# A hybrid encoder's mixer norm, moved into the block of its output projection and done 128 tokens at a time

**Profile.** The page is one execution under the profiler, slowest core; times in us unless marked ns, Lnnn a source line. Parts: engine busy times, 40 slices in busy tenths (PEclk is TensorE's granted clock), DMA queues, the critical chain, the costliest instruction groups (busy, mean ns, idle before and its releaser), DMA issues. The chain is left out here.

```text
span 1854.9 us, 20297 instructions
## 1 busy us (share of the span) xinstructions
PE 1663.2 (90%) x7907; PEld 923.9 (50%) x7907; DVE 575.6 (31%) x1670; ACT 415.1 (22%) x1063; POOL 70.9 (4%) x61
## 2 busy tenths in 40 slices
PE   6897698999989898999989899998899869899996
PEld 5787674333337544333337433332688766433332
DVE  0576633111121523111123311111258563311113
ACT  1574132101012422110110201100367412211111
POOL 1001100000000000000000000000001100000000
PEclk9998899999999999999999999999999889999998
DMA  8703159999996237999998699998660235899995
GB/s 215 205 18 85 32 205 342 371 393 397 392 383 234 109 114 298 393 398 393 392 355 309 219 365 393 398 393 299 171 172 27 74 103 203 322 393 397 394 392 198
DMA packets 276571, 507.62 MB, mean 274 GB/s; under 512 B 29785, under 2 KB 98761, under 8 KB 276474
## 3 DMA queue, kind: packets, MB, share of 16 engines
q1 hardware_dynamic: 271258, 487.41, 72.7%
q0 software_dynamic: 5216, 18.88, 2.6%
HBM read 495.73 MB, written 10.52 MB: 273 GB/s over the span
## 5 line engine op out<-in xcount | busy, mean ns | idle before, releaser
L614 PE MATMUL bank<-WGU,SC 128*64 128x512 f32 x1536 | 339.2, 594 | 2.7 <-ACT SC L666 2.7
L614 PEld LDWEIGHTS bank<-WGU,SC 128*64 128x64 f32 x1536 | 107.6, 137 | 211.0 <-issue 207.5
L648 PE MATMUL bank<-WD,SC 128*64 128x512 f32 x640 | 148.7, 597 | 17.3 <-ACT SC L675 12.4
L722 DVE COPY XT<-bank 64x512 f32<-64x512 f32 x128 | 88.1, 688 | 227.8 <-PE bank L648 226.9
L671 ACT ACTIVATE SC<-bank 128x256 f32<-128x256 f32 x64 | 24.5, 383 | 472.7 <-PE bank L614 472.7
L614 PE MATMUL bank<-M,SC 128*64 128x512 f32 x512 | 120.7, 624 | 8.8 <-DMA M<-moe_w_up 8.8
L659 PE MATMUL bank<-XT,SC 128*128 128x512 f32 x256 | 117.9, 603 | 5.9 <-DVE XT L722 5.9
L716 DVE TENSOR_TENSOR SC<-SC,bank 128x256 f32<-128x256 f32 x64 | 26.6, 416 | 279.2 <-ACT SC L671 279.2
L1538 PE MATMUL bank<-XT,WGU 128*128 128x256 f32 x384 | 91.8, 398 | 11.7 <-ACT WGU L1930 11.7
L1538 PE MATMUL bank<-XT,M 128*128 128x256 f32 x384 | 89.5, 393 | 13.7 <-PEq L154 10.1
L648 PE MATMUL bank<-M,SC 128*64 128x512 f32 x384 | 89.7, 598 | 9.3 <-ACT SC L675 9.3
(11 more groups left out here) (251 smaller groups left out, 2042.0 us busy)
## 6 DMA issues: line engine op xcount, KB each, us to landing
WGU<-moe_w_gate SPq DMA_DIRECT2D x96, 1024.0 KB, 14.5
WGU<-moe_w_up SPq DMA_DIRECT2D x96, 1024.0 KB, 14.3
WD<-moe_w_down SPq DMA_DIRECT2D x40, 2048.0 KB, 16.8
M<-moe_w_down SPq DMA_DIRECT2D x24, 2048.0 KB, 18.7
M<-moe_w_gate SPq DMA_DIRECT2D x32, 1024.0 KB, 15.9
M<-moe_w_up SPq DMA_DIRECT2D x32, 1024.0 KB, 15.4
M<-a_w_in SPq DMA_DIRECT2D x24, 512.0 KB, 6.1
WGU<-a_w_in SPq DMA_DIRECT2D x24, 512.0 KB, 6.6
```

The lines of the kernel that those rows point to most:

```text
L614: last = k.nc.tensor.matmul(k.bank[6][64 * c:64 * c + 64, :], self.T["XG"][:, kk, 64 * b:64 * b + 64], weights[:, kk, :, 256 * c:256 * c + ...
L648: last = k.nc.tensor.matmul(k.bank[7][64 * c:64 * c + 64, :], self.T["HT"][:, f % 2, f // 2, :], weights[:, f, 512 * c:512 * c + 512], sta ...
L722: last = self.k.nc.vector.tensor_copy(self.T["Y"][64 * b:64 * b + 64, 512 * c:512 * c + 512], self.k.bank[7][64 * c:64 * c + 64, :])
```

**Old kernel.**

| what | value |
|---|---|
| median of 3 runs | 1861.0 us (1857.45 to 1863.79) |
| the profiled execution's own time | 1857.06 us |
| its span, mean granted TensorE clock | 1854.9 us, 0.964 |
| busy PE / DVE / ACT | 90% / 31% / 22% |
| TensorE's idle time before expert matmuls L614 (from `M`) until a DMA | 8.8 us in all |
| 700 to 960 us (layer 1 from norm through experts): PE busy, DMA share, rate | 242.72 of 260 us, 1.00, 378 GB/s |
| layer 0: last projection matmul L1894, sigmoid L451 | 272.63 + 20.77 us, 306.69 us |
| layer 1: clock matmuls L259 of `keep_clock(6)` | x12 in 5.39 us |
| VectorE's addition of the shift to `X`, L325 | mean 1225 ns |

**Reference program.**

```python
def reference(x, ...):
    for i in range(DEPTH):                                   # DEPTH = 4
        if kind == 0:   h = gated_deltanet_mixer(x, ...)     # each ends in  o @ w_out
        elif kind == 1: h = windowed_gqa_mixer(x, ...)
        else:           h = multiscale_pool_mixer(x, ...)
        x = _layer_norm(DEEPNORM_ALPHA * x + h, ln_g[i, 0], ln_b[i, 0])
        f = grouped_moe(x, router_w, router_b, moe_w_gate[i], moe_w_up[i], moe_w_down[i])
        x = _layer_norm(DEEPNORM_ALPHA * x + f, ln_g[i, 1], ln_b[i, 1])

def _layer_norm(x, g, b):
    mu = mean(x, -1); xc = x - mu; var = mean(xc * xc, -1)
    return xc * rsqrt(var + LN_EPS) * g + b

# in grouped_moe: scores = sigmoid(x @ router_w); two experts of one group per token
```

**Modification.** The block `norm` after each mixer goes away; the one after the experts stays. Its work is put into the mixer's last block. `out_done` rises when the first token block is projected, when the first half of the second is, and at the end. VectorE starts on the first token block at the first of these. TensorE puts the first block's eight transposes (`norm_turn`) between the two halves of the second block's matmuls. Each token block's scaling is shared: ScalarE takes the lower 512 values, VectorE the upper. The first block is copied to `XT` by ScalarE alone; of the second, VectorE copies four chunks and ScalarE four. The router's matmuls go by token block, with two clock matmuls between in place of six ahead. The sigmoid's table is loaded ahead of the second block's copies. The load queue issues the third expert's weights behind the projection's last matmul, now inside this block.

```diff
+def norm_turn(k, pe, t):
+    s = norm_parts(k)
+    pe.wait_ge(s["xn_ready"].h, s["xn_ready"].at(2 * t + 2))
+    for c in range(NC):
+        last = k.nc.tensor.transpose(k.bank[4 + c // 2][:, (c % 2) * SEQ + t * P:(c % 2) * SEQ + t * P + P],
+                                     k.SC[:, t * D + c * P:t * D + c * P + P], k.ident)
+    last.then_inc(s["ln_turned"].h, 1)
...
+def norm_router(k, pe, t):
+    s = norm_parts(k)
+    for c in range(NC):
+        if t == 0:
+            pe.wait_ge(s["ln_xt_ready"].h, s["ln_xt_ready"].at(c + 1))
+        elif c < 4:
+            pe.wait_ge(s["xt_second_low"].h, s["xt_second_low"].at(c + 1))
+        else:
+            pe.wait_ge(s["xt_second_high"].h, s["xt_second_high"].at(c - 3))
+        k.nc.tensor.matmul(k.bank[t][:, 0:NE], k.XT[:, c, t * P:(t + 1) * P], k.RW[:, c, :], start=(c == 0), stop=(c == NC - 1))
...
+def norm_tail_pe(k, pe, layer):
+    if layer == 0:
+        pe.wait_ge(k.sem("router_loaded").h, 32)
+    norm_router(k, pe, 0)
+    keep_clock(k, 2)
+    norm_turn(k, pe, 1)
+    norm_router(k, pe, 1)
...
+def norm_tail_act(k, act, layer):
+    nc, s = k.nc, norm_parts(k)
+    mv, rstd = k.small[:, 24:28], k.small[:, 28:30]
+    for t in range(NT):
+        act.wait_ge(s["var_ready"].h, s["var_ready"].at(t + 1))
+        nc.scalar.activation(rstd[:, t:t + 1], mv[:, 2 * t + 1:2 * t + 2], ACT.Sqrt).then_inc(s["sqrt_done"].h, 1)
+        act.wait_ge(s["ln_scale_ready"].h, s["ln_scale_ready"].at(t + 1))
+        nc.scalar.activation(k.SC[:, t * D:t * D + HALF], k.bank[2 * t][:, :], ACT.Identity, bias=k.small[:, 12 * t:12 * t + 1],
+                             scale=rstd[:, t:t + 1]).then_inc(s["xn_ready"].h, 1)
+        if t == 1:
+            warm_table(k, ACT.Sigmoid)
+        act.wait_ge(s["ln_turned"].h, s["ln_turned"].at(t + 1))
+        for c in range(4 * t, NC):
+            nc.scalar.activation(k.XT[:, c, t * P:(t + 1) * P], k.bank[4 + c // 2][:, (c % 2) * SEQ + t * P:(c % 2) * SEQ + t * P + P],
+                                 ACT.Identity, bias=norm_column(k, layer, 1, c), scale=norm_column(k, layer, 0, c)) \
+                .then_inc(s["ln_xt_ready" if t == 0 else "xt_second_high"].h, 1)
...
+def norm_tail_dve(k, dve, layer):
+    nc, s = k.nc, norm_parts(k)
+    mv, rstd = k.small[:, 24:28], k.small[:, 28:30]
+    gain, shift = k.LN[:, 0:D], k.LN[:, D:2 * D]
+    chain = s["ln_chain"]
+    n = [0]
+    def link(ins):
+        n[0] += 1
+        ins.then_inc(chain.h, 1)
+        dve.wait_ge(chain.h, chain.at(n[0]))
+    for t in range(NT):
+        stats = k.small[:, 12 * t:12 * t + 12]
+        dve.wait_ge(s["out_done"].h, s["out_done"].at(t + 1))
+        nc.vector.bn_stats(stats[:, 0:6], k.bank[2 * t][:, :]).then_inc(chain.h, 1)
+        n[0] += 1
+        if t == 1:
+            dve.wait_ge(s["out_done"].h, s["out_done"].at(3))
+        link(nc.vector.bn_stats(stats[:, 6:12], k.bank[2 * t + 1][:, :]))
+        link(nc.vector.bn_aggr(mv[:, 2 * t:2 * t + 2], stats))
+        nc.vector.tensor_scalar_add(mv[:, 2 * t + 1:2 * t + 2], mv[:, 2 * t + 1:2 * t + 2], LN_EPS).then_inc(s["var_ready"].h, 1)
+        dve.wait_ge(s["sqrt_done"].h, s["sqrt_done"].at(t + 1))
+        link(nc.vector.reciprocal(rstd[:, t:t + 1], rstd[:, t:t + 1]))
+        nc.vector.scalar_tensor_tensor(stats[:, 0:1], mv[:, 2 * t:2 * t + 1], -1.0, rstd[:, t:t + 1], ALU.mult, ALU.mult) \
+            .then_inc(s["ln_scale_ready"].h, 1)
+        nc.vector.tensor_scalar(k.SC[:, t * D + HALF:t * D + D], k.bank[2 * t + 1][:, :], mv[:, 2 * t:2 * t + 1],
+                                rstd[:, t:t + 1], ALU.subtract, ALU.mult).then_inc(s["xn_ready"].h, 1)
+        if t == 0:
+            dve.wait_ge(s["ln_loaded"].h, s["ln_loaded"].at(32))
+        dve.wait_ge(s["xn_ready"].h, s["xn_ready"].at(2 * t + 2))
+        link(nc.vector.tensor_tensor(k.X[:, t, :], k.SC[:, t * D:t * D + D], gain, ALU.mult))
+        if t == 1:
+            dve.wait_ge(s["ln_turned"].h, s["ln_turned"].at(2))
+            for c in range(4):
+                nc.vector.tensor_scalar(k.XT[:, c, P:2 * P], k.bank[4 + c // 2][:, (c % 2) * SEQ + P:(c % 2) * SEQ + 2 * P],
+                                        norm_column(k, layer, 0, c), norm_column(k, layer, 1, c), ALU.mult, ALU.add) \
+                    .then_inc(s["xt_second_low"].h, 1)
+        nc.vector.tensor_tensor(k.X[:, t, :], k.X[:, t, :], shift, ALU.add).then_inc(s["x_ready"].h, 1)
+    chain.close(n[0])
...
@@ project_out @@
 def project_out(k, pe, w_loaded, WO):
 
     nc = k.nc
+    out_done = k.sem("out_done")
     residual(k)
     pe.wait_ge(w_loaded.h, w_loaded.at(16))
     for t in range(NT):
@@ -391,7 +506,10 @@
                 last = nc.tensor.matmul(k.bank[2 * t + h][:, :], k.XT[:, c, t * P:(t + 1) * P],
                                         WO[:, c, h * HALF:(h + 1) * HALF], start=False, stop=(c == NC - 1),
                                         skip_group_check=True)
-    return last
+            if t == 1 or h == 1:
+                last.then_inc(out_done.h, 1)
+            if t == 1 and h == 0:
+                norm_turn(k, pe, 0)
...
-def project_and_close(k, WO, w_loaded, layer, loads):
-
+def project_and_norm(k, WO, w_loaded, layer, loads):
+    out_done = k.sem("out_done")
     with k.nc.Block() as block:
         @block.sync
         def _(sp):
             load_norm(k, sp, layer, 0)
             loads(sp)
+            sp.wait_ge(out_done.h, out_done.at(3))
+            prefetch_third(k, sp, layer)
 
         @block.tensor
         def _(pe):
             project_out(k, pe, w_loaded, WO)
+            norm_tail_pe(k, pe, layer)
+        @block.scalar
+        def _(act):
+            warm_table(k, ACT.Sqrt)
+            norm_tail_act(k, act, layer)
+        @block.vector
+        def _(dve):
+            norm_tail_dve(k, dve, layer)
+        norm_close(k)
...
@@ gdn_heads @@
             for b in range(2):
                 load_down(k, sp, layer, 2 + b, third_buffers(k)[1][b], k.sem(f"third_wd_loaded{b}"))
+            sp.wait_ge(out_done.h, out_done.at(3))
+            load_gate_up(k, sp, layer, 2, third_buffers(k)[0], gate_up_loaded(k, "third_"))
...
-                        nc.tensor.matmul(k.bank[2 * t + h][:, :], k.XT[:, c, t * P:(t + 1) * P],
-                                         k.M[:, 1024 * c + h * HALF:1024 * c + (h + 1) * HALF],
-                                         start=False, stop=(c == NC - 1), skip_group_check=True)
+                        last = nc.tensor.matmul(k.bank[2 * t + h][:, :], k.XT[:, c, t * P:(t + 1) * P],
+                                                k.M[:, 1024 * c + h * HALF:1024 * c + (h + 1) * HALF],
+                                                start=False, stop=(c == NC - 1), skip_group_check=True)
+                    if half == 1 and (t == 1 or h == 1):
+                        last.then_inc(out_done.h, 1)
+                    if half == 1 and t == 1 and h == 0:
+                        norm_turn(k, pe, 0)
...
             project_out_half(0, 1)
             project_out_half(1, 1)
+            norm_tail_pe(k, pe, layer)
...
         for layer in range(DEPTH):
             mixers[layer % 3](k, layer // 3, layer)
-
-            def more_loads(sp):
-                if layer % 3 == 0:
-                    load_gate_up(k, sp, layer, 2, third_buffers(k)[0], gate_up_loaded(k, "third_"))
-                else:
-                    prefetch_third(k, sp, layer)
-            norm(k, layer, 0, more_loads=more_loads)
             route(k, layer)
             following = layer + 1
...
```

More of the change, by code:

```diff
@@ L371, in norm, with norm_parts, norm_column @@
             xt_ready.close(NC)
+def norm_parts(k):
+    return {n: k.sem(n) for n in ("out_done", "ln_loaded", "var_ready", "sqrt_done", "ln_scale_ready", "xn_ready", "ln_turned",
+                                  "ln_xt_ready", "xt_second_low", "xt_second_high", "x_ready", "ln_chain")}
+def norm_column(k, layer, shift, c):
+    return k.LNT[:, 64 * shift + 2 * layer * NC + c:64 * shift + 2 * layer * NC + c + 1]
+def norm_turn(k, pe, t):
[5 more added lines that the diff above has]
+    last.then_inc(s["ln_turned"].h, 1)
@@ L374, in residual, with norm_close @@
+def norm_close(k):
+    s = norm_parts(k)
+    for name, n in (("out_done", 3), ("ln_loaded", 32), ("var_ready", 2), ("sqrt_done", 2), ("ln_scale_ready", 2), ("xn_ready", 4),
+                    ("ln_turned", 2), ("ln_xt_ready", 8), ("xt_second_low", 4), ("xt_second_high", 4), ("x_ready", 2)):
+        s[name].close(n)
 def residual(k, blocks=range(NT)):
@@ L1056, in pool_mixer @@
         grouped.close(4)
-    project_and_close(k, WO, w_out, layer, lambda sp: load_down(k, sp, layer, 1, k.WD[1], k.sem("wd_loaded1")))
+    project_and_norm(k, WO, w_out, layer, lambda sp: load_down(k, sp, layer, 1, k.WD[1], k.sem("wd_loaded1")))
     w_in.close(16)
@@ L1317, in attention @@
     bias_loaded.close(16 * KVH)
```

(2 more changed lines are left out.)

**After the run.** New time over old: 0.9923, so faster.

The changed kernel takes 1844.1 us (median of five runs, 1841.67 to 1846.41) where the kernel before takes 1857.9 us (median of five): a ratio of 0.9923 with a 95% interval of 0.9907 to 0.9939, faster by 13.8 us. The profiled executions have spans of 1842.1 and 1854.9 us.

The account below looks back on a forecast made before the run. The stage was taken as bound by a chain over VectorE, ScalarE and TensorE plus queues reaching block end, not one engine's throughput. Savings of 4.5 us (attention, pooling) and 3.2 (DeltaNet) per layer sum to 15.4, taken as 14: 1847 us, range 1840 to 1855.

Parts of the forecast that it names:

- The tails: Last projection matmul to router's sigmoid: 13.3 to 8.8 us in attention and pooling layers, 3.2 saved in each DeltaNet layer.
- The transposes between the projection matmuls: Eight transposes among the second block's matmuls; the projection ends 1.0 to 1.3 us later.
- the 0.3 for a wait in the DeltaNet layers: DeltaNet projection: half a block's matmuls take half as long, so some 0.3 us of waiting comes with the transposes.
- The load queue: Third expert's load issues: 7.4 us from projection's end, a tie elsewhere; in DeltaNet layers expected to hold the block to 10.1.
- What follows the tails: Expert stage: waits little for weights, so the earlier start should carry to its end; 14 taken of 15.4 us.
- a weight stream that is nearly saturated: Expert stage: a little of the 15.4 us may be lost where the weight stream is nearly saturated; 14 taken.
- The rival to the forecast: Weight stream sets each expert stage's end; third expert's loads start 1.0 to 1.3 us later; 1866 us; slower given 0.04.

**Why the prediction was right, and where its sum was wrong.**

The prediction was 1847 us, 14 less than the 1861 of then; measured are 1844.1 us and 13.8 less.

**The main cause.** The norm of the first 128 tokens runs while TensorE still projects the second 128. That shortens the tail from the last projection matmul to the router's sigmoid from 13.3 us to 7.7 and 7.6 in the attention and pooling layers and to 9.6 in the two DeltaNet layers; the projection itself grows by 0.9 us, and 15.2 us are left. With this overlap alone undone, and the merged block, the shared scaling and copying and the table load kept, the kernel took 1873.8 us, and 1863.8 with three clock matmuls put in to keep TensorE's clock up. Both are slower than the kernel before (ratios 1.0103 and 1.0034), with tails of 16.2 to 17.3 and of 15.1 to 16.4 us. So with the two blocks in turn and no overlap, the rest of the change gains nothing. Part of that loss is the clock: in the second of these kernels 1.7 of layer 1's 15.1 us are matmuls at a lower granted clock than in the changed kernel, and without them its tail would be about 13.5 us (an estimate), close to the 13.3 before the change.

**The tails: right.** Forecast were 4.5 us saved in each of the attention and pooling layers and 3.2 in each DeltaNet layer, 15.4 in all; the two traces show 4.7, 4.8, 2.8 and 2.8, 15.2 in all. The transposes between the projection matmuls were forecast to cost 1.0 to 1.3 us, the 0.3 for a wait in the DeltaNet layers, and cost 0.9 in every layer: that wait did not come.

**The load queue: right.** It was forecast to hold the block's end in the DeltaNet layers and to tie with VectorE in the others. In layer 0 its last issue ended at 303.29 us, the engines' work at 301.14. With those loads issued one block later the two tails fell from 9.6 to 7.5 us, each by the 2.1 the queue had held. The program's time did not show it: 1842.5 us, with an interval that covers the changed kernel's.

**The shared work: worth little.** Scaling by both engines and copying by both are part of the change, yet with one engine for each the kernel took 1845.8 us, and projection and tail together grew by 0.4 us at most in any layer: the second block's scaling lies beside the router's first half and two clock matmuls, which end after it.

**What follows the tails: wrong, and the errors cancelled.** The forecast took 1.4 us off for a weight stream that is nearly saturated, and nothing else. The two profiled executions lose 2.4 of the 15.2 us, but by larger terms of both signs, so it is luck that the total came out so near. Three things happened there.

- The weight stream took back 4.2 us. In layers 1 and 2 the experts' stretch grew from 233.5 to 235.5 us; TensorE's waits for the third buffer's weights rose from 8.8 to 12.9 us, nearly all of it in these two layers. The four profiled kernels with the overlap have 234.7 to 235.6 us there, the three without it 233.3 to 233.7: whoever starts sooner waits more for weights. This is the term that was mis-sized. The rival to the forecast, that the weight stream sets the end of every expert stage and the time becomes 1866 us, does not hold: in layers 0 and 3 that stretch kept its length within 0.4 us (233.6 to 233.5 and 233.3 to 233.6 us), so the earlier start carried through there.
- The stretch from the sigmoid to the first expert matmul gave 3.1 us, none of it forecast; in layer 1 it took 8.4 us in place of 9.4, and its granted clock went from 0.72 to 0.80.
- Layer 1's expert block ended with a wait of 5.1 us in place of 1.9, and the norm behind it then ran its clock matmuls in 7.1 us in place of 5.4: 4.6 us lost in all, of which layer 2's shorter wait gave 0.5 back. This is a wait for TensorE's instructions, told below: it goes with where they stand in the program, which the change moved, and not with the earlier start.

With 2.5 us less in the last DeltaNet mixer, and 0.4 less ahead of the first two projections, these come to the 12.8 us between the spans. That mixer took 260.8 to 264.4 us over seven profiles of kernels that do not differ in it, so its share is not put down to the change.

**What to carry to other kernels.**

Where a stage ends in a chain over several engines, halve it by tokens and let the first half's chain run under the matmuls of the second; the eight transposes put between those matmuls cost 0.9 us here. The same order without the overlap gained nothing (tails of 15.1 to 17.3 us against 13.3 for one pass over everything), since the halves' chains stand one behind the other, and the matmul engine, idle between them, ran part of them at a lower clock. And look at what else has to reach the end of the block: here a queue that only issues loads ended two of the four blocks, 2.1 us behind the last engine. Taking it off shortened both blocks by that much, though the program's time did not show it.

**What the runs showed of the hardware that was not expected.**

The end of a block at which TensorE jumps over code that is not run takes it about 2 us or about 5, by where its instructions stand. At the end of each expert block TensorE jumps over the overflow's loop. In the seven profiles, of the kernel before, the changed one and its five edits, there are 28 such ends: 17 took 1.77 to 2.03 us and 11 took 4.73 to 6.35, and nothing lay between. In the 11 long ones the last 16 KB load on the instruction queue (q8 on the page) had begun 31.8 to 32.6 us before the last expert matmul ended, in the 17 short ones 5.3 to 29.3 us. In the long ones the next load began 2.0 to 3.5 us behind that matmul, before TensorE went on, in the short ones 2.1 to 3.9 us behind it, after TensorE had gone on. In the changed kernel's layer 1 it began at 950.7 us, 2.0 us behind the last matmul, and took 1.34 us. With 64 instructions put in ahead for TensorE alone, that queue had 67 loads in place of 66, and the long waits left layers 1 and 2 and came to layers 0 and 3. That the piece loaded during a long end holds the jump's target is inferred from these times.

The Trainium skill, page "Runtime: NRT & Kernel Launch", section "Instruction fetch mechanics", says that instructions are refilled in 16 KiB blocks and that a taken branch to a target outside the window has to wait for a fetch. The traces agree: the loads are of 16 KB, and the longer ends take about 3 us more.

Such a wait costs twice. Behind the long end of layer 1, TensorE's granted clock over the next norm's first 6.9 us was 0.75 in place of 1.00, and from there to the pooling layer's projection the kernel took 52.76 us in place of 51.35. Four profiles with a short end in layer 1 have 51.35, three with a long one 52.76, 52.76 and 54.02.
